# Output projection, second norm and feed-forward as one stage with channels on partitions

### What is the reference?

```python
hn = rmsnorm(x, g_norm1)
q, k, v, gb, gc, hc = split(hn @ w_in)
o_attn = stick_breaking(rmsnorm(q), rmsnorm(k), v)        # 1024 wide
o_conv = gb * conv3_causal(gc * hc)                       # 1024 wide
mix = concatenate([rmsnorm(o_attn, g_attn_out), rmsnorm(o_conv, g_conv_out)])
x = x + mix @ w_out
h2 = rmsnorm(x, g_norm2)
x = x + (silu(h2 @ w_gate) * (h2 @ w_up)) @ w_down
```

### Which lines change?

The three stages are replaced by one, `stage_rear`, in one block. All of it has channels on partitions and the 1088 rows moving, in tiles of 364, 364 and 360 rows. The host gives the residual transposed (`x_ownT`), takes the output transposed (`yT`), and cuts the weights into chunks of 128 output channels, each contiguous in HBM (`w_outc`, `w_gatec`, `w_upc`, `w_downc`). The norm factor of the second norm is not applied before the matmuls: `hb` holds `x * g_norm2` in bf16, and the gate and up results are multiplied by the factor `rb`, which is broadcast over partitions by a matmul with a 128x128 matrix of ones. The residual goes out to HBM (`x_keep`) after the output projection and comes back in the down projection, which runs last, over all 44 chunks of `aT` at once. The large buffers of the earlier stages move into one region, `reg`; their instructions stay as they are. The end of `stage_mix` (L809 to L817 on TensorE and L953 to L964 on VectorE) moves to the beginning of the new stage. One more constant is loaded at the start (`g2T`), and `onesb` grows from 128x1 to 128x128.

```diff
-                pe.wait_ge(s_hi, 4)
-                for acc, hi, lo in ((pO, ef[0], ef[1]), (pR, ef[2], ef[3])):
...
-def stage_out(nc, d, sb, ps, sem, mblocks, mixA, mixC, x1, ssq_a, ssq_c, lna, lnc, ra, rc):
...
-def stage_norm(nc, d, sb, ps, sem, tr, x1, mblocks, dstT):
...
-def stage_ffn(nc, d, sb, ps, sem, tiles, mblocks, h2T, x1):
...
+def stage_rear(nc, d, sb, ps, sem, mix, reg, regf, oacc, cacc, onesb, g2T):
+        cts = [(0, 364), (364, 364), (728, 360)]
+        NF, NM = 44, 16
+        NJ, NK = 3 * NM, 3 * NF
...
+            @blk.sync
+            def _(sp):
+                def load_x(mo):
+                    if mo >= 3:
+                        sp.wait_ge(s_xk[mo % 3], 16 * (mo // 3))
+                        sp.wait_ge(s_sq, 3 * (mo - 3) + 3)
+                    sp.dma_start(out=xb[mo % 3], in_=d["x_ownT"][mo]).then_inc(s_xo[mo % 3], 16)
+                for mo in range(3):
+                    load_x(mo)
+                for mo in range(NM):
+                    sp.wait_ge(s_x1, 3 * mo + 3)
+                    sp.dma_start(out=d["x_keep"][mo], in_=xb[mo % 3]).then_inc(s_xk[mo % 3], 16)
+                    if mo + 3 < NM:
+                        load_x(mo + 3)
...
+            @blk.gpsimd
+            def _(pool):
...
+                for mo in range(3):
+                    load_wo(mo)
+                for mo in range(NM):
+                    for ct, (T0, n) in enumerate(cts):
+                        j = 3 * mo + ct
+                        if ct == 0:
+                            pool.wait_ge(s_xo[mo % 3], 16 * (mo // 3 + 1))
+                        pool.wait_ge(s_wv, j + 1)
+                        x = xb[mo % 3][:, T0:T0 + n]
+                        pool.tensor_tensor(out=x, in0=x, in1=wv[j % 2][:, :n], op=ALU.add).then_inc(s_x1, 1)
+                    if mo + 3 < NM:
+                        load_wo(mo + 3)
+                    if mo in (8, 10, 12):
+                        load_gu((mo - 8) // 2)
+                for f in range(3, NF):
+                    load_gu(f)
+                    if f in (28, 32, 36):
+                        load_wd((f - 28) // 4)
+                for mo in range(3, NM):
+                    load_wd(mo)
+            @blk.tensor
+            def _(pe):
+                pe.wait_ge(s_hi, 4)
+                for i in range(2):
+                    for ct, (T0, n) in enumerate(cts):
+                        p = (pA + pC + pS)[3 * i + ct]
+                        pe.matmul(p[:, :n], lhsT=onesb[:, :], rhs=hi[2 * i][:, T0:T0 + n], start=True, stop=False)
+                        pe.matmul(p[:, :n], lhsT=onesb[:, :], rhs=hi[2 * i + 1][:, T0:T0 + n], start=False, stop=True).then_inc(s_M, 1)
+                def sums(j):
+                    mo, ct = divmod(j, 3)
+                    T0, n = cts[ct]
+                    pe.wait_ge(s_sq, j + 1)
+                    pe.matmul(pS[ct][:, :n], lhsT=onesb[:, :], rhs=sq[j % 3][:, :n], start=mo == 0, stop=mo == NM - 1,
+                              skip_group_check=True).then_inc(s_ss, 1)
+                pe.wait_ge(s_ln, 6)
+                for mo in range(NM):
+                    pe.wait_ge(s_wo[mo % 3], 16 * (mo // 3 + 1))
+                    for ct, (T0, n) in enumerate(cts):
+                        j = 3 * mo + ct
+                        if j >= 2:
+                            pe.wait_ge(s_u, j - 1)
+                        for kc in range(8):
+                            ins = pe.matmul(pA[j % 2][:, :n], lhsT=wo[mo % 3][:, kc, :], rhs=mix[:, kc, T0:T0 + n],
+                                            start=kc == 0, stop=kc == 7)
+                        ins.then_inc(s_A, 1)
...
+                        if j >= 3:
+                            sums(j - 3)
+                for f in range(NF):
+                    pe.wait_ge(s_wg[f % 3], 16 * (f // 3 + 1))
+                    for ct, (T0, n) in enumerate(cts):
+                        k = 3 * f + ct
+                        if k < 2:
+                            pe.wait_ge(s_u, NJ - 1 + k)
+                        else:
+                            pe.wait_ge(s_t, k - 1)
+                        if f == 0:
+                            pe.wait_ge(s_h, NJ - 2 + ct)
+                        for kc in range(16):
+                            ins = pe.matmul(pA[k % 2][:, :n], lhsT=wg[f % 3][:, kc, :], rhs=hb[:, kc, T0:T0 + n],
+                                            start=kc == 0, stop=kc == 15)
+                        ins.then_inc(s_G, 1)
+                        if k == 0:
+                            sums(NJ - 3)
...
+                        if k == 0:
+                            sums(NJ - 2)
+                            sums(NJ - 1)
...
+                        if m >= 3:
+                            pe.wait_ge(s_y, m - 2)
+                        for f in range(NF):
+                            if mo == 0 and f == NF - 1:
+                                pe.wait_ge(s_a, NK - 2 + ct)
+                            ins = pe.matmul(pS[ct][:, :n], lhsT=wd[mo % 3][:, f, :], rhs=aT[:, f, T0:T0 + n],
+                                            start=f == 0, stop=f == NF - 1)
```

More of the change, by code:

```diff
@@ L509, in stage_mix @@
         osq = sb("osq", [128, 512], F32, es)
-        oacc = sb("oacc", [128, NOWN], F32, es)
         pS = [ps(f"pS{i}", [128, 2, 512], F32, es) for i in range(2)]
@@ new lines, in _ @@
+                for mo in range(NM):
+                    for ct, (T0, n) in enumerate(cts):
+                        j = 3 * mo + ct
+                        x = xb[mo % 3][:, T0:T0 + n]
+                        act.wait_ge(s_x1, j + 1)
+                        act.activation(out=hb[:, mo, T0:T0 + n], in_=x, func=AF.Copy, scale=g2T[:, mo:mo + 1]).then_inc(s_h, 1)
+                        if j >= 3:
+                            act.wait_ge(s_ss, j - 2)
+                        act.activation(out=sq[j % 3][:, :n], in_=x, func=AF.Square).then_inc(s_sq, 1)
@@ new lines, in product @@
+                def product(k):
+                    f, ct = divmod(k, 3)
+                    T0, n = cts[ct]
+                    b = k % 2
+                    dve.wait_ge(s_si, k + 1)
+                    dve.wait_ge(s_s2, k + 1)
+                    if k == 3 * LATE:
+                        dve.wait_ge(s_C, NJ)
+                        dve.wait_ge(s_sq, NJ)
+                        for i in range(3):
+                            dve.wait_ge(s_xk[i], 16 * ((NM - 1 - i) // 3 + 1))
+                    dve.tensor_tensor(out=aT[:, f, T0:T0 + n], in0=su[b][:, :n], in1=sg[b][:, :n], op=ALU.mult).then_inc(s_a, 1)
@@ new lines, in _ @@
+                for k in range(NK):
+                    ct = k % 3
+                    T0, n = cts[ct]
+                    b = k % 2
+                    if k < 3:
+                        dve.wait_ge(s_rb, 3 if k == 0 else ct + 1)
+                    dve.wait_ge(s_G, k + 1)
+                    if k >= 2:
+                        dve.wait_ge(s_si, k - 1)
+                    dve.tensor_tensor(out=tg[b][:, :n], in0=pA[b][:, :n], in1=rb[ct][:, :n], op=ALU.mult).then_inc(s_t, 1)
+                    if k >= 1:
+                        product(k - 1)
+                    dve.wait_ge(s_U, k + 1)
+                    if k >= 2:
+                        dve.wait_ge(s_a, k - 1)
+                    dve.tensor_tensor(out=su[b][:, :n], in0=pC[b][:, :n], in1=rb[ct][:, :n], op=ALU.mult).then_inc(s_s2, 1)
@@ L1238 @@
+                product(NK - 1)
+                for mo in range(NM):
+                    for ct, (T0, n) in enumerate(cts):
+                        m = 3 * mo + ct
+                        if ct == 0:
+                            dve.wait_ge(s_xr[mo % 3], 16 * (mo // 3 + 1))
+                        dve.wait_ge(s_D, m + 1)
+                        x = xr[mo % 3][:, T0:T0 + n]
+                        dve.tensor_tensor(out=x, in0=pS[ct][:, :n], in1=x, op=ALU.add).then_inc(s_y, 1)
 _NC_CACHE = {}
```

496 lines of the change are left out of this document (188 added, 308 removed).

### What does the profiler show before the change?

How to read it: one execution, slowest core, us unless ns; L and a number is a source line. 1 busy time by engine, 2 the same in 40 slices (tenths; PEclk the granted TensorE clock), 3 DMA queues, 4 the chain that set the end, 5 groups by cost and what they waited for, 6 DMA issues and landing times. The chain is left out here.

```text
span 2576.2 us, 39537 instructions; the slowest of 8 cores (2547.4 to 2576.2 us)
## 1 busy us (share of the span) xinstructions
PE 2211.6 (86%) x13111; PEld 1073.7 (42%) x13111; DVE 1300.6 (50%) x2385; ACT 768.2 (30%) x1962; POOL 303.9 (12%) x314
## 2 busy tenths in 40 slices
PE   2799999999678898884449629999999999999998
PEld 1344444444335454543314314444444444444443
DVE  1243434344368888883314423555455545555556
ACT  1344555554556676674300121000000000000000
POOL 1000000000114333341200000000000000000000
PEclk9899999999889999997769759999999999999999
DMA  9946666654764533318774035453634535436343
GB/s 179 181 101 105 107 123 108 101 110 78 127 127 62 79 59 58 58 23 135 134 176 66 17 50 81 72 76 50 95 54 63 85 50 86 62 52 97 50 66 139
DMA packets 246772, 228.20 MB, mean 89 GB/s; under 512 B 73968, under 2 KB 223856, under 8 KB 239984
## 3 DMA queue, kind: packets, MB, share of 16 engines
q0 software_dynamic: 171744, 119.55, 32.9%
q1 hardware_dynamic: 74832, 106.13, 18.2%
HBM read 306.05 MB, written 39.14 MB: 134 GB/s over the span
## 5 line engine op out<-in xcount | busy, mean ns | idle before, releaser
L436 PE MATMUL pKV<-wA,hnT 128*128 128x512 bf16 (+1 forms) x2112 | 480.8, 387 | 38.7 <-DMA wA<-w_in 38.7
L1225 DVE TENSOR_TENSOR x<-x,pD 128x512 f32<-128x512 f32 (+1 forms) x792 | 483.1, 677 | 0.2
L1192 PE MATMUL pD<-wd,aT 128*128 128x512 bf16 (+1 forms) x1584 | 395.1, 379 | 1.4 <-DVE x L1225 0.5
L1176 PE MATMUL pGt<-h2T,wg 128*128 128x512 bf16 (+1 forms) x2112 | 347.9, 318 | 20.2 <-DMA wu<-w_up 20.0
L1180 PE MATMUL pUt<-h2T,wu 128*128 128x512 bf16 (+1 forms) x2112 | 346.0, 317 | 0.0
L1205 ACT ACTIVATE sg<-pGt 128x512 f32<-128x512 f32 x132 | 62.4, 472 | 935.7 <-PE pGt L1176 935.7
L1218 DVE TENSOR_TENSOR aT<-pUt,sg 128x512 bf16<-128x512 f32 x132 | 70.3, 533 | 510.2 <-PE pUt L1180 510.2
L436 PEld LDWEIGHTS pKV<-wA,hnT 128*128 128x128 bf16 (+1 forms) x2112 | 208.0, 100 | 283.5 <-issue 58.7
L790 PE MATMUL pX<-hTo,wc 128*128 128x390 bf16 (+1 forms) x1152 | 230.9, 322 | 21.1 <-DMA wc<-w_in 13.2
L1176 PEld LDWEIGHTS pGt<-h2T,wg 128*128 128x128 bf16 x2112 | 162.5, 98 | 201.6 <-issue 31.5
L1180 PEld LDWEIGHTS pUt<-h2T,wu 128*128 128x128 bf16 x2112 | 161.3, 98 | 166.1
(11 more groups left out here) (145 smaller groups left out, 2064.3 us busy)
## 6 DMA issues: line engine op xcount, KB each, us to landing
xb<-x_ctx SPq DMA_DIRECT2D x32, 1024.0 KB, 8.6
wg<-w_gate POOLq DMA_DIRECT2D x22, 1024.0 KB, 12.6
wu<-w_up POOLq DMA_DIRECT2D x22, 1024.0 KB, 17.1
wd<-w_down POOLq DMA_DIRECT2D x22, 1024.0 KB, 8.0
wc<-w_in POOLq DMA_DIRECT2D x24, 512.0 KB, 10.7
wA<-w_in POOLq DMA_DIRECT2D x8, 1024.0 KB, 46.0
v_keep<-vst SPq DMA_DIRECT2D x16, 512.0 KB, 8.8
k_keep<-kTst SPq DMA_DIRECT2D x16, 512.0 KB, 6.0
```

The lines of the kernel that those rows point to most:

```text
L436: ins = pe.matmul(pKV[use % 4][:R, :], lhsT=lhs(kc), rhs=w[wi][:, kc, :], start=kc == 0, stop=kc == 15)
L1176: ins = pe.matmul(pGt[b][:, :n], lhsT=wg[wi][:, kc, f * 128:(f + 1) * 128], rhs=h2T[:, kc, T0:T0 + n], start=kc == 0, stop=kc == 15)
L1192: ins = pe.matmul(pD[b][:R, :], lhsT=aT[wi][:, f, m * 128:m * 128 + R], rhs=wd[wi][:, f, nn * 512:(nn + 1) * 512], start=f == 0, stop=f == 1)
L1225: dve.tensor_tensor(out=xs, in0=xs, in1=pD[c % 4][:R, :], op=ALU.add).then_inc(s_x, 1)
```

### How long did it take before?

| What | us |
|---|---|
| median of 3 runs (2577.04 to 2582.55) | 2577.3 |
| span of the profiled execution, core 0, the slowest | 2576.2 |
| spans of the eight cores | 2547.4 to 2576.2 |
| TensorE busy | 2211.6 |
| VectorE busy | 1300.6 |
| ScalarE busy | 768.2 |
| GpSimd busy | 303.9 |

### What did the forecast say?

TensorE's order of work was taken as the bound. 1283.1 beginning + 128.0 projection + 1.0 hand-overs + 648.5 gate and up + 324.2 down + 4.5 tail + 0.7 start = 2390.0; median 1.1 above: 2391 us, range 2378 to 2425.

### Did it help?

In some executions of either kernel the cores of one die run at a lower granted clock (0.86 to 0.87, and 2624.5 us, in one of the changed kernel's five), so medians and ratios are of the other executions alone.

The account below looks back on a forecast made before the run.

Parts of the forecast that it names:

- the projection's DMAs: Output projection: 112 us of DMA engine time in 125 us, taken as 0 extra, with 36 us as far end.
- the beginning: Before the output projection: split, boundary, sums, Ln and first weights put its first matmul at 1283.1 us, before 1323.5.
- Rival A: Output projection is paced by its data, the residual's loads and stores: 10 to 36 us more, 2401 to 2427; chance 0.18.
- rival B: Beginning and hand-over cost more: 5 us each at first weights, `rb` and SBUF lock, up to 2406; chance 0.12.
- The boundary: Block boundary before VectorE's split at the new stage's start: 0.3 us, bounded by 2.3.
- The low clock: First 16 matmuls of the output projection run at the low clock: 2.7 us extra.
- Gate, up and down: Feed-forward matmuls: gate and up 648.5 us, no gain; down 324.2 us against 370 before.
- rival D: Stationary load shows at 364 columns; a pitch of 0.18 us would eat the gain; chance 0.005.
- Rival C: TensorE's clock falls in the new stage's dense matmuls, making the kernel slower below 0.855, for instance 2757; chance 0.015.
- The second norm: Between projection and gate: the stage goes, its factor chain is just hidden; 1.0 us for both hand-overs, far end 5.
- The tail: After the last matmul: one add, one store and the block's end, 4.5 us.
- The SBUF lock: Output projection: VectorE's `wv` could wait for each GpSimd add, making the sum up to 5 us higher.

Follow-up runs that it names:

- experiments 1 and 2: Changed kernel with each residual load queued behind the next store, with three buffers: 2401.1 us (0.9291); the same with four buffers: 2398.8 us (0.9284).
- 6: Changed kernel with six output projection weight chunks loaded at the end of the attention stage: 2407.8 us, ratio 0.9341.
- 12: Changed kernel with only the six gate and up chunks loaded one at a time, behind chunks 1 to 11, not in pairs: 2412.0 us, ratio 0.9332.
- experiment 3: Changed kernel with the first three pairs of gate and up chunks loaded after the projection's last add: 2406.7 us, ratio 0.931.
- experiment 9: Version of experiment 7 with four early weight chunks instead of six, and gate and up chunks loaded one at a time: 2385.9 us, ratio 0.9257.
- experiment 7: Changed kernel with four residual buffers, later load order, six early weight chunks, VectorE's split early, finer waits for norm factors: 2398.3 us, ratio 0.9306.
- experiment 5: Changed kernel with VectorE's split of the sums moved back to the end of the attention stage: 2408.6 us, ratio 0.9342.
- experiment 4: Changed kernel without the residual's store except the last three chunks, so the result lacks the projection's term: 2390.2 us, ratio 0.9253.

### Why was the prediction right or wrong?

**The mechanism of the gain was right, and two terms of the sum were mis-sized: the projection's DMAs, taken at nothing, and the beginning.** The forecast "within 10 us of 2391" was missed by 15 us; 2406.2 lies in the range of 2378 to 2425 because that took in rivals A and B, and the loss is in the main A's.

**The projection.** The amount of its DMAs was forecast well. 112 us of engine time were worked out, and the changed kernel shows a share of 0.81 of 141.3 us, 114:

```profile
1288.00:1429.30 141.30, 130.45 (x814) 80.99 (x815) 78.04 (x143) 45.12 (x92) 54.24 (x66) 0.95 0.81 188
```

Wrong was the step from "112 in 125 fits" to "I take 0". Two things in the diff were not weighed. The text says that each chunk's load waits for the store of the one three before it, but not that the next store stands behind this load in the same queue, so that a landing, and not a rate, must stay under 7.8 us. And three pairs of chunks come within the last half of the stage, so that the mean share says nothing of it. Rival A named the place and its sign ("TensorE waits ... for more than 10 us"), and its lower end, 10 us more, is about what came: 13.2 against the sum. It had 0.18, and the forecast 0.66: too little for a stage whose data left 13 us of room. TensorE waited for `sq` and not for `ua` as that text had it, because the sums three tiles behind are the first to need GpSimd's work.

What tells the parts apart, in the projection's mean over the cores: the order of the queue alone gives 7 us (experiments 1 and 2), six early chunks alone 5 (6), the spread alone nothing (12), leaving the gate chunks for later gives 15 and loses 9 (3), and order, buffers, spread and four early chunks together give all 15 (9). The wait for `sq` needs two things at once, a long landing and a queue that waits for it: it ends when the order is changed, when the gate chunks are taken out, and when the stores are. The gate chunks have a second effect that needs no such queue: with the order mended, projection weights come late behind them, about 8 us. Which of the four early chunks and the spread frees these 8 us was not tried apart; experiment 7 shows that early chunks without the spread don't. Why exactly a landing grows from 6 to 10 us is not shown either: one of 10.2 us was issued at 1338.9, before the first gate chunk.

**The beginning.** 1288.1 against 1283.1. GpSimd's last add ended 0.6 us later than on the core profiled before. The boundary was taken as 0.3 with a bound of 2.3 from VectorE's old work, and is 3.2 after GpSimd's last add: 2.8 more. The split took 4.1 us as forecast, and the chain from there to the last Ln 4.6 where 5.0 were taken. The weights landed 2.1 us after that Ln, since the boundary had delayed their issue too and their 9.4 us were 10.4.

**The low clock** of the projection's first matmuls was forecast at 2.7 us. On core 7 of the changed kernel the first 16 took 3.75 us, 1.3 more than at the high level; on five of its cores they took 2.46, and nothing was lost. It came back where TensorE had waited, as the row at 1392.91 shows: 10.5 + 0.3 of waits and, by difference, 5.5 of low clock (the first 1.3 counted in) make the 16.3 us by which 141.2 exceed 124.9.

**Gate, up and down** came within 1 us of the forecast 972.7. The pitches worked out from 512, 390 and 64 columns held at 364:

```profile
L1140 PE MATMUL pSS<-reg,mix 128*128 128x364 bf16 (+1 forms) x2112 | 324.6, 317 | 0.0
```

The 2112 matmuls of the down projection in 324.6 us are 0.1537 each, where 0.1535 was forecast, and rival D is out. (Its count of 7140 matmuls should be 7152, which changes nothing.) **Rival C** is out by the clock of 1.00 over 948 us. The Trainium skill ("TensorE: Matmul & The Clock Gate", Part 1, the paragraph on the peak-current limiter) says to budget 13/16 of the clock for such a stretch; this trace, with 1.00, doesn't agree.

**The second norm** is hidden as forecast: one wait of 0.3 us for `hb` where 1.0 was taken (0 to 2.4 on the other cores), none for `rb`. **The tail** was 3.2 and not 4.5. **The SBUF lock** of rival B is there, but cost TensorE nothing that shows. VectorE's `wv` add reads two SBUF operands, and 44 of the 48 on core 7 took 0.54 us. The four that shared 0.7 us with a GpSimd add took 1.13 to 1.14: the one at 1391.60 in the rows above ends at 1392.73, 0.39 us after GpSimd's add (1392.34), as if it had waited for that. That agrees with the rule of the Trainium skill ("SBUF — State Buffer", Who interferes with whom). What the prediction had wrong is that `wv` would meet every GpSimd add: where nothing stalls, GpSimd's add of a tile begins when its `wv` has ended and is over before the next `wv` starts, and in experiment 9 none of the 48 on core 0 overlap. Only after a stall, when the adds of waiting tiles follow one another, do they meet for long, and no wait of TensorE for VectorE shows. GpSimd's adds took 0.95 us whether they met one or not, less than the 1.096 for 384 columns.

### What carries over to other kernels?

A load that waits for a store, queued ahead of the next store, turns a queue's throughput into one landing per chunk. Compare that landing, as it is when everything else is in flight, with the time per chunk, and put the load behind the next store. A sum of DMA time that just fits its stage is no zero: ask where in the stage the transfers fall (here a share of 90% cost 13 us in 128). And when a loss needs two things at once, removing one can end it (experiment 3), end a part and uncover a second wait (1 and 2), or only move it (12); a single ablation doesn't tell which.

### What did the runs show of the hardware beyond that?

- GpSimd's end of a block took 3.2 us after its last instruction (all eight cores of the changed kernel), where VectorE's took 0.3 (all cores of experiments 5 and 9), and it waits for the transfers that it has issued: the block ended 2.2 to 2.3 us after their last packet on all cores of experiments 6 and 7. VectorE's split of 4.1 us, placed there in experiment 5, brought the next block only 1.4 us later after GpSimd's last add.
- The rate of GpSimd's queue, whose transfers change f32 weights to bf16, isn't constant. Per busy time of the 16 engines it moved 193 GB/s from 1288 to 1340 (3.49 MB in a share of 34.7%) and 148 from 1352 to 1400 (4.60 MB in 64.8%), while SyncE's, with the residual, moved 297 and 349. SyncE's queue moved much the same amount per us in both stretches, so its traffic alone doesn't explain the slowing; what does was not isolated.
- Behind the twelve matmuls of ones at the 1.2 GHz level (3.6 us) and a pause of 0.9 to 2.2 us the projection began at the 2.4 GHz level on six of eight cores in experiment 4 and at the 1.2 GHz level on two, and the length of the pause doesn't tell them apart: 2.2 us on a core that began high, 1.2 on one that began low.
- A VectorE add of two SBUF operands that met GpSimd's add took 1.13 us for 0.54, and GpSimd's was no longer for it.
